# A decoder layer on eight cores: the FFN's square as a product on POOL instead of an activation on ACT

## The diff under test

The relu stays on ACT, but writes one of two buffers in turn instead of one. The square leaves ACT and becomes a product of the relu buffer with itself on POOL. ACT waits, before a relu, until POOL has read that buffer's previous content; the wait for `actT` to be free goes from ACT to POOL. The product stands in POOL's stream among the DMA issues.

```diff
-        relu_t = sb("relu_t", [128, CH], F32)
+        relu_t = [sb(f"relu_t{i}", [128, CH], F32) for i in range(2)]
...
                     _, n, fc, fs = st
                     b, ready = tok["up", n, fc, fs]
                     act.wait_ge(*ready)
-                    act.wait_ge(*at("act_up"))
-                    act.activation(relu_t, bank[b], AF.Relu).then_inc(*up("act_up"))
-                    evac[b] = at("act_up")
-                    act.wait_ge(*at("act_up"))
-                    if fs == 0 and ("actT_read", fc % 4) in tok:
-                        act.wait_ge(*tok["actT_read", fc % 4])
-                    act.activation(actT[fc % 4][:, fs, :], relu_t, AF.Square).then_inc(*up("act_up"))
-                    tok["actT", n, fc] = at("act_up")
+                    if ("relu_read", fs % 2) in tok:
+                        act.wait_ge(*tok["relu_read", fs % 2])
+                    act.activation(relu_t[fs % 2], bank[b], AF.Relu).then_inc(*up("act_up"))
+                    evac[b] = tok["relu", n, fc, fs] = at("act_up")
                 yield
...
+                elif kind == "up":
+                    _, n, fc, fs = st
+                    pool.wait_ge(*tok["relu", n, fc, fs])
+                    if fs == 0 and ("actT_read", fc % 4) in tok:
+                        pool.wait_ge(*tok["actT_read", fc % 4])
+                    pool.tensor_tensor(actT[fc % 4][:, fs, :], relu_t[fs % 2], relu_t[fs % 2],
+                                       ALU.mult).then_inc(*up("pool_up"))
+                    tok["actT", n, fc] = tok["relu_read", fs % 2] = at("pool_up")
```

More of the change, by code:

```diff
@@ L206, in build @@
                  "pe_ln", "pe_proj", "pe_cmp", "pe_score", "pe_pv", "pe_ret", "pe_wout", "pe_up", "pe_down",
-                 "act_ln", "act_proj", "act_cmp", "act_exp", "act_mask", "act_ret", "act_mix", "act_up",
+                 "pool_up", "act_ln", "act_proj", "act_cmp", "act_exp", "act_mask", "act_ret", "act_mix", "act_up",
                  "dve_ln", "dve_proj", "dve_cmp", "dve_branch", "dve_topk", "dve_ret", "dve_res",
```

## The computation

```python
xn = rms_norm(h, ln1_w[l])
proj = xn @ w_in[l]
...
mix = jnp.concatenate([o_nsa, o_ret], axis=-1)
h = h + mix @ w_out[l]
hn = rms_norm(h, ln2_w[l])
h = h + jnp.square(jax.nn.relu(hn @ w_up[l])) @ w_down[l]
return h
```

## Baseline

| what | before |
|---|---|
| time, median of 3 runs | 2263.14 us (2261.14 to 2400.34) |
| the profiled execution: its time | 2264.75 us |
| the profiled execution: its span on the slowest core | 2262.7 us |
| PE busy | 1936.2 us, 86% |
| ACT busy | 1190.7 us, 53% |
| DVE busy | 1092.0 us, 48% |
| POOL busy | 45.4 us, 2% |
| chain that ended last | PE 65%, DVE 11%, ACT 9%, issue 8%, DMA 5% |

### One profiled run, no edit

How to read it: one execution, slowest core, us unless ns; L and a number is a source line. 1 busy time by engine, 2 the same in 40 slices (tenths; PEclk the granted TensorE clock), 3 DMA queues, 4 the chain that set the end, 5 groups by cost and what they waited for, 6 DMA issues and landing times.

```text
span 2262.7 us, 45634 instructions; the slowest of 8 cores (2252.8 to 2262.7 us)
## 1 busy us (share of the span) xinstructions
PE 1936.2 (86%) x14192; PEld 1023.2 (45%) x14192; DVE 1092.0 (48%) x2810; ACT 1190.7 (53%) x2497; POOL 45.4 (2%) x70
## 2 busy tenths in 40 slices
PE   3557879898898987989889988989889898898899
PEld 1334444444444444545444444444444444454444
DVE  6456744447443474333846474444744347433312
ACT  3245556544665445755564455644466554666451
POOL 2100011100000000000000000000000000000000
PEclk9856989999999998999999999999999999999999
DMA  9960399964222541214443344225422254222533
GB/s 183 166 161 2 112 205 187 202 227 168 78 101 76 177 168 66 106 66 151 150 145 131 131 159 159 102 87 177 168 85 94 75 180 147 76 76 76 187 135 127
DMA packets 74851, 298.02 MB, mean 132 GB/s; under 512 B 8896, under 2 KB 29504, under 8 KB 49024
## 3 DMA queue, kind: packets, MB, share of 16 engines
q1 hardware_dynamic: 42912, 240.55, 30.5%
q0 software_dynamic: 31712, 54.56, 12.7%
HBM read 279.39 MB, written 43.52 MB: 143 GB/s over the span
## 4 chain that ended last, share of the span: by engine, by line
PE 65%; DVE 11%; ACT 9%; issue 8%; DMA 5%; DVEq 0%; POOL 0%; ACTq 0%; POOLq 0%; SPq 0%
PE pb L753 19%; PE pb L769 19%; PE pb L636 5%; PE pb L658 4%; PE pb L737 3%; ACT sb_PT L889 2%; DMA sb_WS<-w_in 2%; PE pb L532 2%; PE pb L477 2%; PE pb L544 2%; PE pb L461 2%; ACT sb_relu_t L923 2%; PE pb L622 1%; DVE sb_xh L1163 1%; ACT sb_tokb L800 1%
## 5 line engine op out<-in xcount | busy, mean ns | idle before, releaser
L889 ACT ACTIVATE sb_PT<-pb 128x512 bf16<-128x512 f32 (+3 forms) x1056 | 462.6, 484 | 327.9 <-PE pb L658 199.1
L753 PE MATMUL pb<-sb_T,sb_WS 128*128 128x512 bf16 x2048 | 508.0, 396 | 25.0 <-ACT sb_PT L889 6.8
L769 PE MATMUL pb<-sb_WS,sb_actT 128*128 128x512 bf16 x2048 | 483.0, 383 | 5.1 <-DVE sb_xh L1171 3.8
L1171 DVE TENSOR_TENSOR sb_xh<-sb_xh,pb 128x512 f32<-128x512 f32 x256 | 174.9, 686 | 385.7 <-PE pb L769 384.6
L753 PEld LDWEIGHTS pb<-sb_T,sb_WS 128*128 128x128 bf16 x2048 | 197.4, 101 | 260.2 <-issue 75.8
L769 PEld LDWEIGHTS pb<-sb_WS,sb_actT 128*128 128x128 bf16 x2048 | 195.2, 98 | 223.2 <-issue 16.3
L923 ACT ACTIVATE sb_relu_t<-pb 128x512 f32<-128x512 f32 x256 | 152.7, 597 | 215.0 <-PE pb L753 212.8
L636 PE MATMUL pb<-sb_QT,sb_ksT 96*128 96x512 bf16 (+3 forms) x640 | 216.2, 357 | 3.5 <-ACT sb_QT L897 1.4
L658 PE MATMUL pb<-sb_vs_aug,sb_PT 128*128 128x65 bf16 x2176 | 169.0, 194 | 23.4 <-ACT sb_PT L889 21.7
L658 PEld LDWEIGHTS pb<-sb_vs_aug,sb_PT 128*128 128x128 bf16 x2176 | 132.3, 98 | 120.0 <-issue 46.3
L928 ACT ACTIVATE sb_actT<-sb_relu_t 128x512 bf16<-128x512 f32 x256 | 161.2, 630 | 27.1 <-ACT sb_relu_t L923 0.4
(11 more groups left out here) (172 smaller groups left out, 2384.8 us busy)
## 6 DMA issues: line engine op xcount, KB each, us to landing
sb_WS<-kept SPq DMA_DIRECT2D x175, 1024.0 KB, 5.8
kept<-sb_WS POOLq DMA_DIRECT2D x25, 1024.0 KB, 12.1
sb_xh<-x SPq DMA_DIRECT2D x32, 512.0 KB, 5.1
out<-sb_xh SPq DMA_DIRECT2D x32, 512.0 KB, 3.1
sb_xs<-x SPq DMA_DIRECT2D x28, 512.0 KB, 3.9
sb_WS<-w_up POOLq DMA_DIRECT2D x8, 1024.0 KB, 18.0
sb_WS<-w_down POOLq DMA_DIRECT2D x8, 1024.0 KB, 18.7
sb_WS<-w_in POOLq DMA_DIRECT2D x5, 1024.0 KB, 22.8
```

What stands on the lines that cost most here:

```text
L753: mm = pe.matmul(bank[b], w[:, kc, fs * 128:(fs + 1) * 128], T8[1][:, kc, :], start=kc == 0, stop=kc == 7, skip_group_check=True)
L769: mm = pe.matmul(bank[b], actT[fc % 4][:, fs, t * 128:(t + 1) * 128], w[:, fs, nh * 512:(nh + 1) * 512], start=fc % 2 == 0 and fs == 0, st ...
L889: act.activation(PT[slot][:, lo:hi], bank[b][:, lo:hi], AF.Exp, scale=0.125).then_inc(*up("act_exp"))
L1171: dve.tensor_tensor(dst, dst, bank[b], ALU.add).then_inc(*up("dve_res"))
```

## Expected

The prediction took TensorE as the bound, busy 86% of the span, with ACT holding it up only by short waits. A gain of 26 us less a price of 8 gave 18 us off, so 2245 us, range 2212 to 2272.

## On the chip

Run time went down by 1.0%.

The changed kernel took 0.990 of the time before, 95% interval 0.9863 to 0.9937: 2240.70 and 2242.12 us in two of its four runs, about 22.6 us less than 2263.14.

A forecast was written before the change was run, and what follows sets the result against it.

The forecast's parts named there:

- 26 less 8: Whole kernel: about 26 us gained on exponentials less 8 us paid for POOL's product, 18 us, so 2245 us.
- The way of the gain: ACT's stream: squares are not directly on PE's path; the gain lies in exponentials that run late behind them.
- The gain, 26 us: PE's waits for exponentials, 72.4 and 6.8 us: a third given to the squares, 79 / 3, about 26 us.
- up to 27 us: ACT's idle time before the 256 squares, taken off ACT along with their own 161 us.
- The price, 8 us: Product on POOL: 4 us at most at the last FFN's joints, plus 4 us for collisions and weight loads.
- the square's later arrival: Three joints of the lone last FFN: the square comes 0.1 to 1.4 us later, 4 us at most.
- collisions with DVE and to products behind weight loads: POOL against DVE, and POOL's products behind its weight loads in the second chunk: 4 us added for both.
- the forecast's bounds of 0.69 to 2.07 us: One product on POOL: DVE's nearest operation, 0.69 us, as lower bound, three times that as upper.
- The way to the other side, 2314 us: POOL blocks DVE's two-SBUF-input operations, or its load waits hold ACT: 0.2 us per 256 steps, 2263 + 51; block's chance 0.04.

## Afterwards

### Why the prediction was right, and where its terms were off

The main cause: the change frees ACT's stream, so that the attention's exponentials run sooner and TensorE waits less for them, and it pays back a large part of that, some 24 of 53 us shown, because POOL's product, which reads SBUF, holds up DVE's operations that read two tiles from SBUF. Leaving the square out altogether, with nothing on POOL, took 53 us off (0.9764 of the time before, 2209.7 us); adding to that kernel a product on POOL that nobody uses gave 24 us back (0.9871), and a fill on POOL of nearly the same length, which reads nothing, gave back 4, which the spread of its runs does not tell from nothing. The change itself stands at 0.990, 22.6 us less.

- **The time.** 2245 us was forecast, within 2212 to 2272; 2240.7 and 2242.1 were measured. That the sum came so near was luck in part: gain and price were both taken too small, and their errors nearly cancelled. 26 less 8 was forecast; 53 (with the square left out) less 31 (from there to the changed kernel) was measured.

- **The way of the gain.** The forecast held that the squares are not on TensorE's path themselves, and cost it time as exponentials run late behind them in ACT's stream. Right. TensorE's waits for the FFN's own activations stayed near 2 us, its main wait for exponentials went from 72.4 to 37.5 us on the same core. With a square of a constant tile, which nobody reads, added on ACT after each relu of the changed kernel, it rose again to 61.1 us and the time to 1.0047 of before.

- **The gain, 26 us.** The forecast gave the squares a third of the 79 us that TensorE waits for exponentials. This term was mis-sized. Those waits fell by half, not by a third (79 to 38 us), TensorE's own work got shorter too (see the clock), and one part of the gain had no term of its own: the wait between relu and its square. With every square kept on ACT, but reading the buffer of the step before, the kernel already took 0.991, 20 us less. A square that needs the relu ahead started 0.69 us after it, one that does not 0.50; with the start of the next operation the pair held ACT for 1.23 us instead of 1.02. The forecast counted only the idle time that the profile puts there, up to 27 us, and the lost overlap of neighbours is no idle time: it made ACT's busy time 27 us longer (1190.7 against 1164.0). From there, leaving the squares out gave another 33 us (0.991 to 0.9764). Putting their time back into the changed kernel cost 22 us by the profiled executions and 33 by the ratios, the latter with runs that spread by 24 us.

- **The price, 8 us.** This term was off by the largest factor: 31 us were measured. The forecast gave 4 us to the square's later arrival, and 4 us to collisions with DVE and to products behind weight loads together. POOL's product took 1042 ns, inside the forecast's bounds of 0.69 to 2.07 us, and the later square has at most its share of the 6.6 us that stay open below. But DVE's work rose from 1092 to 1133 us without a new instruction: a product of two 128x4 tiles went from a mean of 167 to 282 ns, and where it met a product of POOL it ended with that, 1.03 us beside 1.04. With one of its inputs in PSUM it took 162 ns. TensorE's waits for DVE rose by 13.6 us. The Trainium skill says that a DVE instruction with two SBUF inputs contends with a POOL instruction that reads SBUF, not with one that only writes it (SBUF — State Buffer, Who interferes with whom); the trace agrees, with 282 against 167 ns for such an operation, 425 ns as before for one whose large input lies in PSUM, and 166 ns for the first beside a fill on POOL, which only writes.

- **The clock.** It was not in the forecast. With the unused product added to the kernel without the square, TensorE was busy 1933.7 us on core 1 instead of 1917.9 for the same matmuls, and its mean granted clock there was 0.951 instead of 0.958, so more of the span ran at the lower of its two levels, 1.2 instead of 2.4 GHz. Some of that fell ahead of the first product and is not its price. As a mean of the eight cores the span lacked 11 us more of full clock (94.1 to 105.5) while it grew by 27.0 us, so about two fifths of the product's price appear in the clock; on core 1 TensorE's waits for DVE rose by 12.5 us (169.6 to 182.1). By the same measure about 8 us of the gain of leaving the square out are clock (101.9 to 94.1). That TensorE's additional waits are what lowered the clock is possible, but no run took the one without the other.

- **The way to the other side, 2314 us.** The forecast's rival was that POOL's products block DVE, or that POOL's waits for loads hold ACT through the two relu buffers, at 0.2 us of TensorE's time in each of 256 steps. The block is real, but it costs some 24 us in all, 0.09 us for a step. The other half is small: ACT waited 6.7 us for POOL on the slowest core, 6 times, and 10.3 us on core 1.

What stays open: the 6.6 us between the changed kernel and the one without the square that has the unused product (0.990 and 0.9871, intervals that overlap) may be the later square, other values, or nothing. How the block's price divides among DVE's operations was not measured: with the 128x4 product's inputs moved to PSUM in 128 of 192 cases the changed kernel took 0.9872, an interval that overlaps its own.

### What to carry to other kernels

An operation moved to an engine that is idle is not free while its reads of SBUF hold up a busy one: look for the busy engine's rows whose mean grows without a new instruction, and give one of their inputs to PSUM if they stand in the way (here that freed the operation, while the time did not move beyond the measurement). And before an operation is moved off an engine, look at what it needs of its neighbour there: a dependent pair loses its overlap as well as the idle time shown, and here squaring the buffer of the step before, in a kernel whose slices land one step late, gave 20 us where the change gave 22.6, with no other engine taking part.

### What the hardware showed unexpectedly

- A pair of activations in which the second needs the first holds ACT's stream 0.21 us longer (1.23 against 1.02 us), of which the profile shows about 0.1 us as idle time (27.1 us over 256) and as much as busy time (1190.7 against 1164.0 us).
- A fill on POOL of 954 ns leaves DVE's two-input product at 166 ns; a product on POOL of 1043 ns takes it to 265.
- DVE can be kept out for longer than one product. At the first FFN step after POOL's weight loads, three products ran on POOL back to back, and a 128x4 product on DVE lasted through them:

```profile
303.67 0.89 POOL L1195 DMA_DIRECT2D sb_WS<-w_up  x1 [0.44 <-ACT sb_relu_t L924]
...
304.16 3.48 DVE L1066 TENSOR_TENSOR sb_ff<-sb_rdi,sb_gates 128x4 f32<-128x4 f32 x1
304.57 3.03 POOL L1236 TENSOR_TENSOR sb_actT<-sb_relu_t 128x512 bf16<-128x512 f32 x3
```

It began 0.41 us ahead of the first product, while POOL was still issuing a DMA, so what held it at the start is not told apart here. On this core it happened once; of the 192 such operations all others that were held ended within 1.04 us. On core 3 one lasted 2.37 us, to the end of the second of three products in a row, and it too began ahead of the first (by 0.29 us) while POOL was issuing a DMA; on the other six cores the longest took 1.04 to 1.26 us.
